# A two-layer trunk on eight cores: conv normalisation beside the last projections, undivided halves of the output projection, another order of layer 1

**Profiler page.** How to read it: one execution, slowest core, us unless ns; L and a number is a source line. 1 busy time by engine, 2 the same in 40 slices (tenths; PEclk the granted TensorE clock), 3 DMA queues, 4 the chain that set the end, 5 groups by cost and what they waited for, 6 DMA issues and landing times.

```text
span 1250.5 us, 22583 instructions; the slowest of 8 cores (1228.0 to 1250.5 us)
## 1 busy us (share of the span) xinstructions
PE 989.1 (79%) x8048; PEld 518.2 (41%) x8048; DVE 585.2 (47%) x1003; ACT 564.8 (45%) x865; POOL 104.4 (8%) x164
## 2 busy tenths in 40 slices
PE   0089999789887887841368888889939998999996
PEld 0044444445444443321244455445424444444443
DVE  1033353234454585363696645556621244353455
ACT  2056664453333336453566665777634314214110
POOL 3010000101010110011001120110000000000000
PEclk9999999999999999965558989999969999999998
DMA  9999750977665371159516696983393030311212
GB/s 179 143 197 232 194 173 22 256 231 232 185 190 158 69 196 61 56 118 183 183 37 135 176 186 150 222 209 111 111 265 114 1 135 18 118 68 68 84 52 84
DMA packets 97978, 175.22 MB, mean 140 GB/s; under 512 B 19464, under 2 KB 65688, under 8 KB 96464
## 3 DMA queue, kind: packets, MB, share of 16 engines
q0 software_dynamic: 56528, 82.35, 30.0%
q1 hardware_dynamic: 41344, 91.45, 24.8%
HBM read 152.89 MB, written 52.46 MB: 164 GB/s over the span
## 4 chain that ended last, share of the span: by engine, by line
PE 59%; DMA 10%; DVE 9%; ACT 9%; issue 7%; another core or an unknown queue 4%; DVEq 0%; POOL 0%; SPq 0%; ACTq 0%; POOLq 0%
PE psd L939 11%; PE psd L930 10%; PE psd L1103 7%; PE psd L1133 7%; PE psb L1054 6%; PE psd L1092 4%; PE psd L1006 4%; PE psd L1025 3%; DMA XY<-xs 2%; DMA XY<-ebias 2%; DVE QKT L1433 2%; ACT TMP L1217 2%; ACT TMP L1220 2%; DVE TNB L1502 2%
## 5 line engine op out<-in xcount | busy, mean ns | idle before, releaser
L1277 ACT ACTIVATE PT<-psd 128x768 bf16<-128x768 f32 (+1 forms) x236 | 174.0, 773 | 85.0 <-PE psd L1006 82.4
L930 PE MATMUL psd<-HT,W0B 128*128 128x512 bf16 (+2 forms) x672 | 145.4, 366 | 7.9 <-DVE QKT L1433 7.9
L1092 PE MATMUL psd<-REG,ZGA 128*128 128x512 bf16 x400 | 90.7, 389 | 2.7 <-DVE ZGA L1601 2.7
L930 PEld LDWEIGHTS psd<-HT,W0B 128*128 128x128 bf16 x672 | 62.4, 99 | 72.5 <-issue 13.0
L939 PE MATMUL psd<-WAR,HT 128*128 128x512 bf16 x400 | 90.0, 387 | 1.8 <-DVE HT L1381 1.2
L1103 PE MATMUL psd<-ZGA,REG 128*128 128x512 bf16 x384 | 90.8, 383 | 0.0
L1133 PE MATMUL psd<-WO,ZGA 128*128 128x512 bf16 x384 | 85.5, 384 | 3.2 <-DVE ZGA L1621 3.2
L1433 DVE SCALAR_TENSOR_TENSOR QKT<-psd,PRM,TMP 128x512 bf16<-128x512 f32 (+2 forms) x56 | 39.9, 712 | 94.4 <-ACT TMP L1220 94.2
L1006 PE MATMUL psd<-WAR 64*128 64x128 bf16 x792 | 57.8, 243 | 33.2 <-ACT PT L1277 27.6
L939 PE MATMUL psd<-W0B,HT 128*128 128x512 bf16 x280 | 74.0, 422 | 11.6 <-DVE QKT L1433 11.6
L1549 DVE TENSOR_TENSOR PT<-PT,ET 128x1280 bf16<-128x1280 bf16 (+1 forms) x68 | 54.9, 807 | 57.4 <-ACT PT L1277 57.4
(11 more groups left out here) (156 smaller groups left out, 1555.1 us busy)
## 6 DMA issues: line engine op xcount, KB each, us to landing
WAR<-sW SPq DMA_DIRECT2D x34, 480.0 KB, 5.1
sY<-XY POOLq DMA_DIRECT2D x25, 512.0 KB, 4.0
REG<-xs SPq DMA_DIRECT2D x19, 512.0 KB, 8.3
XY<-xs SPq DMA_DIRECT2D x17, 512.0 KB, 5.8
YR<-sY SPq DMA_DIRECT2D x16, 512.0 KB, 5.9
XY<-ebias POOLq DMA_DIRECT2D x8, 832.0 KB, 8.1
REG<-w_ada POOLq DMA_DIRECT2D x12, 512.0 KB, 9.9
ys<-YR POOLq DMA_DIRECT2D x12, 512.0 KB, 2.9
```

Of the source, the lines that this page charges most:

```text
L930: mm = pe.matmul(ps[:, :N], lhsT=w[:, k, col:col + 128], rhs=hT[:, k, :N], start=(k == 0), stop=(k == 7))
L1092: mm = pe.matmul(ps[:, :], lhsT=H1[s % 2][:, k, jj * 128:(jj + 1) * 128], rhs=WUT[:, 4 * n:4 * n + 4, k * 128:(k + 1) * 128], start=(k == ...
L1277: act.activation(out=pt[:, :, 3 * gi:3 * gi + k, :].rearrange("p h a b -> p h (a b)"), in_=bank_s.tile(*lab)[:, :, :k * 128], func=AF.Exp) ...
```

**Timings so far.**

| | us |
|---|---|
| median of three runs (1249.18 to 1255.85) | 1249.59 |
| the profiled execution's own time | 1252.03 |
| span of its slowest core, 6 | 1250.5 |
| busy: PE, DVE, ACT, POOL | 989.1, 585.2, 564.8, 104.4 |
| phase A, first projections | to 214.8 |
| phase A, second half | 214.8 to 538.6 |
| tables ET done | 613.7 |
| last attention step | 903.3 |
| layer 1's projections | 935.0 to the end |

**Task.**

```python
a, b, ga, q, k, v, gb = split(h @ w_in)
q = rms_norm(q, q_norm); k = rms_norm(k, k_norm)
y_conv = silu(layer_norm(conv31(a * sigmoid(b)) + conv_b, ln_g, ln_b))
y_att  = softmax(q @ k.T * scale + bias, masked to an 8x16 window, plus all context keys) @ v
out0   = concat([y_conv * silu(ga), y_att * silu(gb)]) @ w_out
u, g   = split(h1 @ w_in_1)
out1   = (pool(u) @ pool_w * pool_scale * silu(g)) @ w_out_1
```

**Patch.**

- **Start.** DVE halves the conv weights ahead of the second stage's tiles and no longer ahead of the first's. On POOL the store sW stands behind the four loads of W0B.
- **Second half of phase A.** `bank_a` has six tiles. GB comes ahead of V, and is one Silu on ACT straight into its tile, with no DVE operation. CV stands in two of three steps (was three of five), LW three to a step (was two). LX and LT follow each other group by group: LT moves from phase B into the GB and V steps of stages 3 and 4 (28 of them, the last two at the end), with a Silu on ACT and one operation on DVE. V32 and K32 become one ring of four.
- **Phase B.** ACT's exponential writes ET as it is wanted; the mask is in the loaded table (−1e4), so its 416 KB load and DVE's multiplications go. OP comes in halves of eight matmuls. Tiles n = 0 to 7 now have OP of tiles 0 to 2 beside them, 8 to 11 OP 3 to 9 and MB 0 to 6, 12 to 15 OP 10 to 13 and the other five MB, and so on. POOL issues MB's loads at ET7. CL comes after OP of tile 23.
- **Phase C.** Z1, the pooled and gated tile, is double, and the output projection of the group before stands between the two halves of the next group's transposes; the last groups' projections are interleaved with the short last group.

```diff
@@ order_a2
-    ln = sum(norm_steps(), [])
+    ln = norm_work()
-        work = [[("V", s, jj)] for jj in range(len(tiles))] + [[("GB", s, c)] for c in range(4)] + [[("SV", s), ("QM", s, 0)]]
+        work = [[("GB", s, c)] for c in range(4)] + [[("V", s, jj)] for jj in range(len(tiles))] + [[("SV", s), ("QM", s, 0)]]
+        first_qm = len(work) - 1
-            if (i > 1 or (i == 1 and w >= 9)) and g < NGRP and w % 5 in (0, 2, 4):
+            if (i > 1 or (i == 1 and w >= 9)) and g < NGRP and w % 3 != 2:
             elif g == NGRP:
-                out += ln[:2]
-                ln = ln[2:]
+                n = lts = 0
+                while ln and n < 4:
+                    if ln[0][0] == "LT" and (w >= first_qm or lts == 2):
+                        break
+                    if ln[0][0] == "LR" and w <= first_qm:
+                        break
+                    if ln[0][0] == "LW" and n == 3:
+                        break
...
@@ out_steps
-        steps += [[("OP", n, 0, 0)], [("OP", n, 0, 1)] + ([("FQ", n - 1), ("XR", n + 1)] if n > 0 else []),
-                  [("OP", n, 1, 0)], [("OP", n, 1, 1), ("FIN", n)]]
+        steps += [[("OP", n, 0)] + ([("FQ", n - 1), ("XR", n + 1)] if n > 0 else []), [("OP", n, 1), ("FIN", n)]]
@@ order_b
-    out = spread(att_steps(0, 8), lt_steps((0, 1)) + ets + lt_steps((2, 3)))
-    out += spread(att_steps(8, 12), lt_steps((4, 5, 6)) + out_steps(0, 6))
-    out += spread(att_steps(12, 16), after_tiles(out_steps(6, 11), mods, 2))
+    out = spread(att_steps(0, 8), [[]] * 4 + ets + out_steps(0, 3))
+    out += spread(att_steps(8, 12), after_tiles(out_steps(3, 10), mods[:14], 1))
+    out += spread(att_steps(12, 16), after_tiles(out_steps(10, 14), mods[14:], 2))
...
-    out += [("CL",), ("T2", 24)]
+    out += [("T2", 24)]
     last = out_steps(23, 25)
-    for st in last[:-1]:
+    out += last[0] + last[1] + [("CL",)]
+    for st in last[2:-1]:
         out += st
@@ order_c
-        out += trans(s + 1)
-        if s > 0:
-            for jj in range(4):
-                out += [("CO", s - 1, jj, 0), ("CO", s - 1, jj, 1), ("CS", s - 1, jj)]
+        if s == 0:
+            out += trans(1)
+        elif s < last:
+            t = trans(s + 1)
+            out += t[0:2] + outs(s - 1, 0) + t[2:4] + outs(s - 1, 1) + outs(s - 1, 2) + outs(s - 1, 3)
+        else:
+            out += trans(NSUP) + outs(s - 1, 0) + [("CU", NSUP, 0, 0), ("CU", NSUP, 0, 1)] + outs(s - 1, 1)
+            out += win(s, 0, 4) + outs(s - 1, 2) + win(s, 4, 8) + outs(s - 1, 3)
@@ build_program
-    bank_a = ring("bank_a", PSF[0:5])
+    bank_a = ring("bank_a", PSF[0:6])
-        pool.wait_ge(*cwh_done.of("CWH"))
-        pool.dma_start(out=sW, in_=CWB).then_inc(*cw_out.landed("CW"))
         pool.wait_ge(*mod0_mm.of("mod0"))
         for g in range(4):
             pool.dma_start(out=W0B[:, :, g * 512:(g + 1) * 512], ...
+        pool.wait_ge(*cwh_done.of("CWH"))
+        pool.dma_start(out=sW, in_=CWB).then_inc(*cw_out.landed("CW"))
...
+                act.activation(out=TMP[nta % 4][:, :N], in_=bank_v.tile("LT", grp, c)[:, :N], func=AF.Silu, scale=SM[:, LG + c:LG + c + 1],
+                               bias=SM[:, LB + c:LB + c + 1]).then_inc(*sn_done.up(grp, c))
...
-                act.activation(out=EB[h % 2][:], in_=EB[h % 2][:], func=AF.Exp).then_inc(*eb_exp.up(h))
+                act.activation(out=ET[:, h, :, :].rearrange("p a b -> p (a b)"), in_=EB[h % 2], func=AF.Exp).then_inc(*et_done.up(h))
```

More of the change, by code:

```diff
@@ L226, in conv_cols, with norm_work @@
     return 1024 + 98 * w0, [(12 + w0 + i, 98 * i, 98) for i in range(min(5, 21 - w0))]
[L229 to L234, removed]
+def norm_work():
+    work = [("LW", w) for w in range(33)] + [("LR",)]
+    done = 0
+    for g in range(7):
+        last = conv_cols(g)[1][-1][0]
+        work += [("LX", w) for w in range(done, last + 1)] + [("LT", g, c) for c in range(4)]
+        done = last + 1
+    return work
 def after_tiles(steps, extra, each):
@@ L240, in after_tiles @@
     for i, st in enumerate(steps):
-        out.append(st)
-        if i % 2 == 1:
-            out += extra[i // 2 * each:(i // 2 + 1) * each]
+        out += [st] + extra[i * each:(i + 1) * each]
     return out
@@ L290, in trans, with outs, win @@
         return [("CT", s, p) for p in range(4)] if s <= NSUP else []
+    def outs(s, jj):
+        return [("CO", s, jj, 0), ("CO", s, jj, 1), ("CS", s, jj)]
+    def win(s, c0, c1):
+        return [("CD", s, cc) for cc in range(c0, c1)]
+    last = NSUP - 1
     out = trans(0)
-    for s in range(NSUP + 1):
-        nx = norm(s + 1)
-        for jj in range(len(SUPC[s][1])):
+    for s in range(NSUP):
+        nx = norm(s + 1) if s < last else []
+        for jj in range(4):
             out += [("CU", s, jj, 0), ("CU", s, jj, 1)] + nx[jj:jj + 1]
@@ L299, in order_c @@
                 out.append(("CD", s - 1, cc))
-            if s < NSUP:
-                out.append(("CG", s, cc))
-        out += trans(s + 1)
-        if s > 0:
-            for jj in range(4):
-                out += [("CO", s - 1, jj, 0), ("CO", s - 1, jj, 1), ("CS", s - 1, jj)]
+            out.append(("CG", s, cc))
+            if s == last and cc == 3:
+                out += norm(NSUP)
+        if s == 0:
[6 more added lines that the diff above has]
+            out += win(s, 0, 4) + outs(s - 1, 2) + win(s, 4, 8) + outs(s - 1, 3)
+    for jj in range(4):
+        out += outs(last, jj)
     return out
@@ L767, in pool_program @@
         pool.drain().then_inc(*phase_a.up("end"))
-        pool.dma_start(out=EM[:], in_=emask).then_inc(*em_in.landed("EM"))
         for h in range(2):
@@ L893, in pe_program @@
                 continue
+            if kind == "LT":
+                _, grp, c = lab
+                col, parts = conv_cols(grp)
+                if c == 0:
+                    if grp == 0:
+                        pe.wait_ge(*fl_in.of("FL"))
+                    pe.wait_ge(*lx_done.of(parts[-1][0]))
+                if free := bank_v.vacant():
+                    pe.wait_ge(*free)
+                ps = bank_v.take("LT", grp, c)
+                for w, c0, n in parts:
+                    mm = pe.matmul(ps[:, c0:c0 + n], lhsT=UW[:, w, c * 128:(c + 1) * 128], rhs=FLIP[:, 0:n], start=True, stop=True)
+                mm.then_inc(*lt_mm.up(grp, c))
+                continue
             if kind not in ("U", "GA", "V", "GB", "QM", "QB", "KT"):
@@ L959, in pe_program @@
                 mm.then_inc(*cw_mm.up(k, n))
-            elif kind == "LT":
-                _, grp, c = lab
-                col, parts = conv_cols(grp)
-                if c == 0:
-                    if grp == 0:
-                        pe.wait_ge(*fl_in.of("FL"))
-                    pe.wait_ge(*lx_done.of(parts[-1][0]))
-                if free := bank_o.vacant():
-                    pe.wait_ge(*free)
-                ps, _ = bank_o.take("LT", grp, c)
-                for w, c0, n in parts:
-                    mm = pe.matmul(ps[:, c0:c0 + n], lhsT=UW[:, w, c * 128:(c + 1) * 128], rhs=FLIP[:, 0:n], start=True, stop=True)
-                mm.then_inc(*lt_mm.up(grp, c))
             elif kind == "MB":
@@ L1038, in pe_program @@
             elif kind == "OP":
[L1039 to L1040 removed]
+                _, n, nn = lab
+                if nn == 0:
                     if n == 0:
@@ L1047, in pe_program @@
                         pe.wait_ge(*zc_done.of(6, 3))
-                if part == 0:
-                    if free := bank_o.vacant():
-                        pe.wait_ge(*free)
-                    bank_o.take("OP", n, nn)
-                ps = bank_o.tile("OP", n, nn)[0]
-                for k in range(4 * part, 4 * part + 4):
+                if free := bank_o.vacant():
+                    pe.wait_ge(*free)
+                ps = bank_o.take("OP", n, nn)[0]
+                for k in range(8):
                     mm = pe.matmul(ps[:, :], lhsT=z_tile(n, k), rhs=WO0[:, k, nn * 512:(nn + 1) * 512],
                                    start=(k == 0), stop=(k == 7))
-                if part == 1:
-                    mm.then_inc(*op_mm.up(n, nn))
+                mm.then_inc(*op_mm.up(n, nn))
         pe.wait_ge(*ob_done.of(NT - 1, 1))
@@ L1355, in dve_program @@
                 tg = gt_a(s, jj)
+                if s == 1 and jj == 0:
+                    dve.wait_ge(*cw_in.of("CW"))
+                    dve.tensor_scalar(out=CWB, in0=CWB, scalar1=0.5, scalar2=None, op0=ALU.mult).then_inc(*cwh_done.up("CWH"))
                 if jj == 0:
```

175 lines of the change are left out of this document (74 added, 101 removed).

**Predicted.** DMA bounds the start, PE most later stretches, with idle waits for tables, DVE and scaled q and k. Terms −9 − 34 − 8 − 38 − 4 − 12 = −105 on 1252.0 give 1147 us; range 1106 to 1190.

**Effect.** Run time went down by 5.7%.

The changed kernel takes 1181.87 us (median of four runs, 1173.14 to 1187.13), the kernel before beside it 1252.49: a ratio of 0.9429, 95% interval 0.9354 to 0.9504. The forecast was 1147, the range 1106 to 1190: inside, with two thirds of the gain that was summed, but above the forecast's own band of 1125 to 1165.

The account below looks back on a forecast made before the run.

Parts of the forecast that it names:

- (b): Second half of phase A: −34 us, including all 39.6 of waits for scaled q and k and −8 for the clock.
- (e): Junction into layer 1: −4 us, as the last tile's load no longer queues behind layer 1's first loads.
- (a): Start, up to U: −9 us, with U at 60, token loads putting 8 us on the path of U's weights.
- starved exponentials: Rival in attention: undivided output-projection halves leave ScalarE dry, up to 28 us, time 1175; chance 0.15.
- The fuller gain: Rival: waits go more fully, (b) −55 and (d) −55, time 1109; chance 0.13.
- the terms beside the tile: Second half of phase A: conv waits −6, LT arriving +7.5, statistics three to a step +8, ScalarE nearly binding +4 us.
- rival of phase A bound by ScalarE and DVE: Phase A bound by these engines rather than PSUM tiles: (b) gives only 10 us, time 1171; chance 0.17.
- (c): To the end of the bias tables: −8 us, 5.7 from DVE's multiplications and 2.4 from the mask's load.
- (d): Attention: −38 us, from 289.6 to 251, made of 22 and 215 of PE work and 14 idle.
- 22 at the lower clock: Attention's first 49.9 us: PE work left without LT, 22 us at the lower clock, 11 at the upper.
- The slower rival: Sample attention: the clock does not rise, 215 us of work become 394, +179, time 1326; chance 0.03.
- (f): Layer 1: −12 us, −6 from waits for the modulated tile and −6 at the end.

Follow-up runs that it names:

- e4: Changed kernel with the output projection again in quarters of four matmuls: attention 245.9 us for 246.0, ratio 0.9376 to the kernel before.
- e7: Changed kernel with the second stage's first token loads held until U's second weight block landed: U starts at 52.7 us for 64.3, ratio 0.9312 to the kernel before.
- e6: Changed kernel with only bank_a back from six tiles to five: second half of phase A 334.1 us for 305.6, ratio 0.9692 to the kernel before.
- e9: Changed kernel with each conv group's scaling (LX) issued one group ahead: second half of phase A 291.1 us for 305.6, ratio 0.9305 to the kernel before.
- e3: Changed kernel with output-projection weights and cached keys/values loaded after the last bias table's load: tables 42.8 us for 66.0, attention 270.1 for 246.0, ratio 0.9387.
- e1: Changed kernel with CL back before the last tile's transposes: junction to layer 1 27.8 us for 36.5, ratio 0.9290 to the kernel before.
- e5: Changed kernel with layer 1 in the old order: layer 1 takes 313.6 us for 301.3, ratio 0.9519 to the kernel before.

**Why the prediction held in part.**

Of the 32 us by which the stages fall short of the sum, (b) is 16.6, (e) 9.9 and (a) 3.9. The time lies where the prediction had put two rivals, 1171 and 1175. The second, starved exponentials, is ruled out by e4, and the first is half true, so the number alone confirms neither. The fuller gain did not come either.

- **(a), mis-sized.** The step "I put 8 of it on the path" failed: the token loads put 11 us on the weights (56.3 for 45.0 in the traces; 11.6 by e7). The mechanism was the one given: loads issued by SP delayed those of POOL by nearly their own length. The Trainium skill (DMA: Bandwidth & Descriptors, "Issuing engines are not separate DMA queues") says that loads run on the same 16 DMA engines whichever engine starts them. These two runs agree.
- **(b), the sixth tile: right in the mechanism, wrong in its size.** Two steps of (b) failed. The first is "I take all 39.6 off", with −8 for the clock: 17.3 of these waits stayed, and the clock is 0.95 before and after (median of the cores), because new waits took the place of the old. The sixth tile is worth 28.5 by e6, not 47.6. Its lead was misread, too. By the order of the two kernels, a block-diagonal matmul with five tiles takes over the projection's tile of the group just before, not "of the group before last"; with six, the projection that comes next takes over that tile. That is one block-diagonal matmul later, 0.22 us, and not "one group (1.73 us, rows 8)".
- **(b), the terms beside the tile.** The second step that failed is LT, priced by its matmuls alone, +7.5, where its wait for the scaling on DVE and the low clock behind it are 14.5 more (e9). Yet the terms beside the tile, −6 + 7.5 + 8 + 4 = +13.5, came to 11.1 by e6: that is luck, as LT's waits alone exceed it, and what made up for them stays open. The +8 for the statistics was the right place; two to a step give back 6.1.
- **(b), its signs and rival.** Of the signs named for (b) none came: rows of q and k at 10.0 and 7.3, a stage of 305.6, a clock under 0.97. The rival of phase A bound by ScalarE and DVE was half true: DVE was late, ScalarE (2.2 + 2.0 us of waits) was not.
- **(c)** came as summed, though the stage is still set by loads: the table's exponential waits 37.7 us in all for them in the changed kernel's groups of ACT. The e3 run, with the tables' loads first, ends it 23.2 us sooner. No run separates the mask's load from DVE's multiplications.
- **(d)** came as summed, −36.8 for −38, but by two errors that nearly cancel, which is luck. PE's work is 225.5 and not 237: the step "22 at the lower clock" failed, as the clock was at 0.82 in the first 25 us and 0.88 in the first 50 (core 2), so most of that work ran at the upper level. PE's idle time is 22.4 and not 14: the modulation's waits fell from 10.6 to 1.7 as forecast, but those for the exponentials grew from 6 to 14. The slower rival, a clock that stays low, did not occur.
- **(e), wrong in sign.** The step "next late is this load. Small: −4" named the right wait and gave it a gain. The loads that set the end had been moved behind a load that waits for a slot: +5.9, and e1 takes 8.7 off by that order alone.
- **(f)** came as summed, and e5 shows that it is the order of layer 1 that did it.
- The time is also 17.5 us above the median core, as core 2 was the slowest, for 11.9 before (1250.5 against 1238.6). The interval of the ratio is wide, as the runs lie between 1173 and 1187. Core 2's attention is 12.9 longer than the median: PE works there for 231.6 us in place of 225.5, at a granted clock of 0.94 over the stage (0.98 on core 6), and is idle for 27.4 in place of 22.4. What made it so stays open.

**What to carry to other kernels.**

When work is moved beside a dense engine, price the wait for its input and what the engine's clock does after it, not only its instructions: here 9.3 us of matmuls came with 14.5 us of waits and low clock, and one group of lead removed them. A load that is moved behind another in a queue inherits that one's wait for its slot, so ask of each moved load what stands before it and when that can go. In a stretch where the DMA engines were full, another order of the loads only moved the wait: to the next reader of a load, and to an engine that waited for a store.

**What was not expected of the hardware.**

Short waits cost nearly twice their length here: without LT's four, 8.1 us in all and 2.9 at most, the stage was 14.5 us shorter, and the same matmuls took 6.5 us less, at a higher clock (e9). And one PSUM tile more in a ring of five was worth 28.5 us of 334 (e6), more than the 21 us of waits that it removed: PE's work, too, was 7.0 us less.
